# A hybrid encoder layer on eight cores: how the first tiles are loaded, the token order of the first gate and up products, and the bank layout of one 64-token down product

## The diff under test

Tiles 0 to 16 are loaded one by one; tile t is issued once tile t - 4 has landed, tile 4 also once the second half of the first gate weights has landed, and tile 12 once the first down weights have. The first two chunks of the first item are computed in two halves of 256 tokens (`first_units`): tiles 0 and 1 for both chunks, with the transposes of tiles 2 and 3 in between, then tiles 2 and 3; all four transposes had stood ahead of the first matmul. In `down`, tile 16 (64 tokens) writes both column halves into one bank, partitions 0 to 63 and 64 to 127, with the two halves alternating inside the loop over chunks; the number of matmuls is the same, and VectorE reads its part from there.

```diff
--- before.py
+++ after.py
@@ -250,7 +250,7 @@
         pg, pu, pd = [B1, B2], [B3, B4], [B5, B6, B7]
 
 
-        l_idf = sem("l_idf"); l_xt = [sem(f"l_xt{i}") for i in range(4)]; l_x = [sem(f"l_x{i}") for i in range(5)]; l_gb = sem("l_gb")
+        l_idf = sem("l_idf"); l_xt = [sem(f"l_xt{i}") for i in range(4)]; l_gb = sem("l_gb")
         l_wga = sem("l_wga"); l_wua = sem("l_wua")
         l_wg = [sem(f"l_wg{i}") for i in range(2)]
         l_wu = [sem(f"l_wu{i}") for i in range(2)]
@@ -370,16 +370,16 @@
                 e.dma_start(out=gb[:], in_=src.partition_broadcast(128)).then_inc(l_gb, 16)
 
             e.dma_start(out=idf[:], in_=ident_d).then_inc(l_idf, 16)
-            for t in range(4):
-                e.dma_start(out=xres[:, t, :], in_=x_in[t * 128:(t + 1) * 128, :]).then_inc(l_xt[t], 16)
-                if t == 0:
+            for t in range(NT):
+                if t == 1:
                     gain(0, n_ffn1)
-            for g in range(1, 4):
-                if g == 2:
-                    w.wait_ge(l_wu[0], 16)
-                e.dma_start(out=xres[:, 4 * g:4 * g + 4, :],
-                            in_=x_in[g * 512:(g + 1) * 512, :].rearrange("(t p) d -> p t d", p=128)).then_inc(l_x[g], 16)
-            e.dma_start(out=xres[0:64, 16, :], in_=x_in[2048:2112, :]).then_inc(l_x[4], 16)
+                if t == 4:
+                    w.wait_ge(l_wg[0], 16)
+                if t == 12:
+                    w.wait_ge(l_wd[0], 16)
+                w.wait_ge(l_xt[t % 4], 16 * (t // 4))
+                e.dma_start(out=xres[0:rows_of(t), t, :],
+                            in_=x_in[t * 128:t * 128 + rows_of(t), :]).then_inc(l_xt[t % 4], 16)
             e.dma_start(out=memt[:], in_=mem_in.rearrange("(t p) d -> p t d", p=128)).then_inc(l_mem, 16)
             for tt, dd in ((lb2, lb2_d), (gn, gn_d)):
                 e.dma_start(out=tt[:], in_=dd).then_inc(l_sm, 16)
@@ -789,6 +789,29 @@
                 xnT, wgs, wus, wds, sg, hT = ffn_mem[p]
                 nb = (NBF1, NBF2)[p]
 
+                def first_units():
+                    norm_T(NBF1)
+                    norm_T(NBF1 + 1)
+                    for half in range(2):
+                        cols = slice(256 * half, 256 * half + 256)
+                        w.wait_ge(s_xTc, NBF1 + 2 * half + 2)
+                        for fi in range(2):
+                            w.wait_ge(l_wga, 16)
+                            for k in range(KC):
+                                mm = e.matmul(pg[fi][:, cols], lhsT=wgs[0][:, k, fi * 128:(fi + 1) * 128], rhs=xnT[0][:, k, cols],
+                                              start=(k == 0), stop=(k == KC - 1))
+                            if half == 1:
+                                mm.then_inc(s_pg, 1)
+                            w.wait_ge(l_wua, 16)
+                            for k in range(KC):
+                                mm = e.matmul(pu[fi][:, cols], lhsT=wus[0][:, k, fi * 128:(fi + 1) * 128], rhs=xnT[0][:, k, cols],
+                                              start=(k == 0), stop=(k == KC - 1))
+                            if half == 1:
+                                mm.then_inc(s_pu, 1)
+                            if half == 0:
+                                norm_T(NBF1 + 2 + fi)
+                    norm_T(NBF1 + 4)
+
                 def gate_up(i):
                     gi, b = ITEMS[i]
                     gf = FG[gi][1]
@@ -797,7 +820,7 @@
                     nxt = FT[b + 1] if gi == 0 and b < 4 else []
                     k_w = 16 * (3 * p + gi // 2 + 1)
                     w.wait_ge(s_xTc, nb + FT[b][-1] + 1)
-                    for fi in range(gf):
+                    for fi in range(2 if p == 0 and i == 0 else 0, gf):
                         u = p * UA + U[i] + fi
                         if gi == 0 and fi < 2:
                             w.wait_ge(l_wga, 16 * (p + 1))
@@ -838,14 +861,25 @@
                     w.wait_ge(s_h, p * UA + U[i + 1])
                     for ti, t in enumerate(FT[b]):
                         rows = rows_of(t)
+                        if t == 16:
+                            w.wait_ge(s_xa, d - 2)
+                            for fi in range(gf):
+                                for dh in range(2):
+                                    mm = e.matmul(pd[d % 3][dh * 64:(dh + 1) * 64, :], lhsT=hT[i % 2][:, fi, ti * 128:ti * 128 + 64],
+                                                  rhs=wds[s][:, fi, dh * 512:(dh + 1) * 512], start=(fi == 0), stop=(fi == gf - 1))
+                                    if fi == gf - 1:
+                                        mm.then_inc(s_pd, 1)
+                            continue
                         for dh in range(2):
-                            w.wait_ge(s_xa, d - 2)
+                            w.wait_ge(s_xa, d - 1 if d == p * XA + DN[i] + 1 and b == 0 and gi > 0 else d - 2)
                             for fi in range(gf):
                                 mm = e.matmul(pd[d % 3][0:rows, :], lhsT=hT[i % 2][:, fi, ti * 128:ti * 128 + rows],
                                               rhs=wds[s][:, fi, dh * 512:(dh + 1) * 512], start=(fi == 0), stop=(fi == gf - 1))
                             mm.then_inc(s_pd, 1)
                             d += 1
 
+                if p == 0:
+                    first_units()
                 gate_up(0)
                 for i in range(NI):
                     if i + 1 < NI:
@@ -1247,8 +1281,6 @@
                 else:
                     attn_o(a, 1)
 
-            for t in range(4):
-                norm_T(NBF1 + t)
             ffn(0)
             conv()
             pairs(4)
@@ -1325,7 +1357,7 @@
 
                 def sq(t):
                     if p == 0:
-                        w.wait_ge(l_xt[t] if t < 4 else l_x[t // 4], 16)
+                        w.wait_ge(l_xt[t % 4], 16 * (t // 4 + 1))
                     square(nb + t, t)
 
                 def cp(t):
@@ -1716,7 +1748,8 @@
                             w.wait_ge(s_pd, d + 1)
                             if gi >= 1:
                                 w.wait_ge(s_xa, d - 33)
-                            e.scalar_tensor_tensor(out=xres[0:rows, t, dh * 512:(dh + 1) * 512], in0=pd[d % 3][0:rows, :], scalar=0.5,
+                            part = pd[(d - dh) % 3][dh * 64:(dh + 1) * 64, :] if t == 16 else pd[d % 3][:, :]
+                            e.scalar_tensor_tensor(out=xres[0:rows, t, dh * 512:(dh + 1) * 512], in0=part, scalar=0.5,
                                                    in1=xres[0:rows, t, dh * 512:(dh + 1) * 512], op0=ALU.mult, op1=ALU.add).then_inc(s_xa, 1)
                             d += 1
```

## The program it belongs to

```python
def swiglu(x, w_gate, w_up, w_down):
    return (jax.nn.silu(x @ w_gate) * (x @ w_up)) @ w_down

def encoder_layer(x, conv_buf, s0, mk, mv, lb, w):
    x = x + 0.5 * swiglu(rms_norm(x, w['ffn1_norm']), ...)      # D_MODEL 1024, D_FF 2816
    z = rms_norm(x, w['mix_norm']) @ w['w_in']
    ...                                                          # conv group, HGRN2 group
    x = x + jnp.concatenate([y_conv, y_hgrn], axis=-1) @ w['w_out']
    x = x + mem_attend(rms_norm(x, w['xattn_norm']), mk, mv, w['xattn_wq'], w['xattn_wo'])
    x = x + 0.5 * swiglu(rms_norm(x, w['ffn2_norm']), ...)
    return x, new_buf, new_s
```

## Where the time went without the edit

| | before |
|---|---|
| time, median of 3 runs | 1671.15 us (1670.34 to 1672.14) |
| profiled execution: own time, span of the slowest core | 1669.91 us, 1668.3 us |
| spans of the 8 cores | 1661.6 to 1668.3 us |
| busy: PE, PEld, DVE, ACT, POOL | 91%, 47%, 50%, 34%, 12% |
| chain that ended last: PE, DVE, DMA, issue | 77%, 6%, 5%, 4% |
| DMA busy in the first two of 40 slices | 9 and 9 tenths, 201 and 220 GB/s |

### Its profile

The page is one execution under the profiler, slowest core; times in us unless marked ns, Lnnn a source line. Parts: engine busy times, 40 slices in busy tenths (PEclk is TensorE's granted clock), DMA queues, the critical chain, the costliest instruction groups (busy, mean ns, idle before and its releaser), DMA issues.

```text
span 1668.3 us, 26350 instructions; the slowest of 8 cores (1661.6 to 1668.3 us)
## 1 busy us (share of the span) xinstructions
PE 1512.7 (91%) x9124; PEld 776.3 (47%) x9124; DVE 835.7 (50%) x1298; ACT 563.0 (34%) x1067; POOL 195.8 (12%) x315
## 2 busy tenths in 40 slices
PE   4899999999999878767899798899999999999996
PEld 2454455544544444543444344354454544444543
DVE  2454333353446746443666656476553434444457
ACT  4421212222112333355666664365531111111133
POOL 3210000000000211220111111121310000000012
PEclk9999999999999989788999899899999999999998
DMA  9925235656032663412332322942504020540014
GB/s 201 220 45 89 48 73 95 109 101 120 1 51 101 178 110 91 124 60 68 125 102 77 127 106 74 176 50 51 76 14 76 1 39 1 76 65 12 1 51 158
DMA packets 91969, 139.58 MB, mean 84 GB/s; under 512 B 15787, under 2 KB 65835, under 8 KB 90561
## 3 DMA queue, kind: packets, MB, share of 16 engines
q0 software_dynamic: 53488, 56.77, 23.6%
q1 hardware_dynamic: 38353, 81.12, 14.5%
HBM read 155.27 MB, written 37.15 MB: 115 GB/s over the span
## 4 chain that ended last, share of the span: by engine, by line
PE 77%; DVE 6%; DMA 5%; issue 4%; ACT 4%; SPq 2%; POOL 2%; DVEq 0%; ACTq 0%; POOLq 0%
PE ps_ta L808 9%; PE ps_tb L808 9%; PE ps_tc L821 9%; PE ps_td L821 9%; PE ps_tg L844 6%; PE ps_tf L844 6%; PE ps_te L844 6%; DMA sb_wu_f<-w1u 2%; PE ps_tT L753 2%; DMA sb_xres<-x2d 1%; PE ps_tc L1196 1%; PE ps_tc L1002 1%; SPq L441 1%; PE ps_tb L1002 1%; PE ps_ta L885 1%
## 5 line engine op out<-in xcount | busy, mean ns | idle before, releaser
L1350 ACT ACTIVATE sb_sg_f<-ps_ta 128x512 f32<-128x512 f32 (+2 forms) x110 | 57.5, 522 | 466.5 <-PE ps_ta L808 463.9
L1679 DVE TENSOR_TENSOR sb_hT_f<-sb_sg_f,ps_td 128x512 bf16<-128x512 f32 (+2 forms) x110 | 65.3, 593 | 236.4 <-PE ps_td L821 236.4
L808 PE MATMUL ps_ta<-sb_xnT_f,sb_wg_f 128*128 128x512 bf16 (+2 forms) x880 | 178.8, 347 | 4.1 <-ACT sb_xnT_f L1296 2.7
L1679 DVE TENSOR_TENSOR sb_hT_f<-sb_sg_f,ps_tc 128x512 bf16<-128x512 f32 (+2 forms) x110 | 65.3, 594 | 233.9 <-PE ps_tc L821 229.4
L821 PE MATMUL ps_tc<-sb_xnT_f,sb_wu_f 128*128 128x512 bf16 (+2 forms) x880 | 175.8, 343 | 3.2 <-DMA sb_wu_f<-w1u 2.4
L808 PE MATMUL ps_tb<-sb_xnT_f,sb_wg_f 128*128 128x512 bf16 (+2 forms) x880 | 175.1, 342 | 0.0
L821 PE MATMUL ps_td<-sb_xnT_f,sb_wu_f 128*128 128x512 bf16 (+2 forms) x880 | 175.0, 342 | 0.0
L844 PE MATMUL ps_tg<-sb_wd_f,sb_hT_f 128*128 128x512 bf16 (+1 forms) x500 | 130.2, 379 | 3.1 <-DVE sb_xres L1719 3.0
L844 PE MATMUL ps_tf<-sb_wd_f,sb_hT_f 128*128 128x512 bf16 (+1 forms) x500 | 130.1, 379 | 0.8 <-DVE sb_xres L1719 0.2
L844 PE MATMUL ps_te<-sb_wd_f,sb_hT_f 128*128 128x512 bf16 (+1 forms) x496 | 129.3, 379 | 1.0 <-DVE sb_xres L1719 0.4
L1350 ACT ACTIVATE sb_sg_f<-ps_tb 128x512 f32<-128x512 f32 (+2 forms) x110 | 57.5, 522 | 193.8 <-PE ps_tb L808 192.4
(11 more groups left out here) (308 smaller groups left out, 1978.8 us busy)
## 6 DMA issues: line engine op xcount, KB each, us to landing
sb_xres<-x1d SPq DMA_DIRECT2D x16, 512.0 KB, 3.4
y_out<-sb_yb SPq DMA_DIRECT2D x16, 512.0 KB, 2.7
x2d<-sb_xres SPq DMA_DIRECT2D x14, 512.0 KB, 2.6
sb_xres<-x_in SPq DMA_DIRECT2D x3, 2048.0 KB, 19.2
x1d<-sb_xres SPq DMA_DIRECT2D x3, 2048.0 KB, 6.7
sb_wd_f<-w1d POOLq DMA_DIRECT2D x5, 1024.0 KB, 16.4
sb_wd_f<-w2d POOLq DMA_DIRECT2D x5, 1024.0 KB, 9.8
sb_wg_f<-w1g POOLq DMA_DIRECT2D x4, 1024.0 KB, 16.1
```

The lines of the kernel that those rows point to most:

```text
L808: mm = e.matmul(pg[u % 2][:, 0:n], lhsT=wgs[s][:, k, fi * 128:(fi + 1) * 128], rhs=xnT[b][:, k, :], start=(k == 0), stop=(k == KC - 1))
L1350: e.activation(out=sg[u % 2][:, 0:n], in_=pg[u % 2][:, 0:n], func=AF.Silu).then_inc(s_sg, 1)
L1679: e.tensor_tensor(out=hT[i % 2][:, fi, 0:n], in0=sg[u % 2][:, 0:n], in1=pu[u % 2][:, 0:n], op=ALU.mult).then_inc(s_h, 1)
```

## Measured

Run time stayed within half a per cent, down by 0.35%.

The changed kernel takes 1665.14 us, the median of 7 executions (six from 1663.21 to 1669.14, one at 1770.14), against 1671.2 us for the kernel before, timed beside it. The ratio is 0.9965, with a 95% interval of 0.9952 to 0.9977. The forecast was 1662.3 us, with a range of 1657 to 1667.

What follows compares the result with a forecast made beforehand. TensorE was taken to bound both feed-forward steps, busy 91% of the span, with loads setting its pace only in the first 57 us. The sum 1671.15 - 8.8 (pairs) + 0 (start) gave about 1662.3 us, between 1657 and 1667.

Steps and rivals of the forecast that it cites:

- The pairs: Tile 16's down product in both feed-forward steps: its 88 matmuls overlap as 44 pairs at 0.216 us, saving 9.5 us, 8.8 net.
- the very end: Last item of tile 16's down product: most of its 0.86 us is given back, as two VectorE additions follow the last matmul.
- the old product: Sign for overlap: the product at L1217, already in the new form, starts its 16 matmuls 0.18 us apart, within 2.7 us.
- The start: First loads: the token wait goes and a wait for weights replaces it, 0 us, give or take 5.
- the wait for tokens: At the start, the chain's wait for the tokens of tiles 8 to 11, until 52.6 us: its 14.85 us go.
- a wait for the second up weights: At the start, tiles 4 to 11 compete with these weights, which then land between 38 and 45 us instead of 37.7.

## Afterwards

### Why the prediction was right in its sum and wrong in a step

**The main cause.** The kernel went from 1671.2 to 1665.1 us, and what the change gains in the code that it touches comes from one thing: the two 512-column halves of the 64-token tile now run at the same time on TensorE. Its 88 matmuls keep the engine busy for 11.8 us instead of 23.1. The stretch from the first down matmul to the convolution stage fell from 501.6 us to between 497.1 and 497.5, the one with the second feed-forward step from between 504.1 and 504.6 to between 500.1 and 500.6: 4.2 and 3.9 us on the mean. With the new bank layout alone both stretches were the same as with the whole change; with the new loads and token halves alone both stayed as before; with tile 15's product put between the two halves, in the same one bank, TensorE was busy with them for 23.5 us and both stretches were back, at 502.1 and 505.5.

**The pairs: right, a little too large.** I forecast 44 pairs at 0.216 us, 9.5 us, less 0.7 at the very end: 8.8. The two stretches gave 8.1. Half of the pairs are worth 4.75 us. The stretch with the second step gave 3.9, about that less what its end was to give back. The stretch with the first step gave 4.2: a wait of 1.31 us for a bank goes at its end, but the next transposes wait 3.25 us for VectorE, 1.04 before. What I left out comes behind that wait: on five of the eight cores the granted clock is then 0.50 to 0.60, eight matmuls are busy for 3.05 to 3.62 us instead of 1.89, and 1.7 to 2.9 us are lost, most of them in the stretch that follows. That the old product already ran in such pairs I read from matmuls that start 0.18 us apart against 0.216; this shows pairs only with the granted clock beside it, 0.58 there, at which a single one would take 0.37. The Trainium skill, page TensorEngine Tiling (Array Packing), section Key Properties, says that tiles of the array operate independently and can load weights and multiply in parallel. The trace agrees, with 11.8 us for 88 matmuls of 379 to 403 ns each.

**What the argument left out: the bank.** I counted the overlap only. With the halves in two banks as before, but in different partitions, they started within 0.03 us of each other, and yet 3 of the 4 us in the first stretch and 2 of the 4 in the second were lost: a pair that needs two of the three banks waits for VectorE to empty the second, 5.0 us in sum. One bank for both is, in this kernel, a condition of most of the gain and not a detail.

**The start: the step that failed.** I said that the wait for tokens would go and that a wait for the second up weights would take its place, because tokens would compete with them: 0 us, give or take 5. The size held by luck (the first down matmul came 1.6 us later on the mean, 68.2 us against 66.6), and the mechanism did not. I put the landing of those weights at 38 to 45 us; they landed at 29.4, and no core waited for them. I also counted the 14.85 us that the load of tiles 8 to 11 took as a wait that would go, though TensorE stood still for only 3.57 us of it. What came in its place is another wait: TensorE, which starts its first product 5 us earlier than before, stands still for 8.1 us because tile 4 is issued only when the third weight piece has landed (25.4 us) and takes 9.56 us to land. Gating tile 4 on the piece before cut this wait to 3.5 us and brought the first down matmul to 65.1 us, though 2.6 us came back as a wait further on, in the end for tile 7; that kernel took 1658.5 to 1660.9 us. I had looked at which transfer competes with which, and not at the first tile that the new gate holds.

**From the stretches to the time.** The sum of 1671.15 - 8.8 + 0 took it that what each core gains the slowest gains too. The mean core gained 7.7 us (1664.8 to 1657.1), the slowest 4.7, and the median time 6.1. Stretch by stretch, the slowest core came to the first down matmul 0.6 us earlier and gained 4.1 and 4.3 us in the two feed-forward stretches, but its middle, which the change does not touch, took 4.3 us more. That middle took 590.6 to 594.2 us over the eight cores before and 580.8 to 598.3 after. Of the 17.5 us between the extreme cores, 11.1 arise where tokens are loaded again for the attention: one core waits 8.4 us there and the other not, and the granted clock is 0.88 against 1.00. Why this wait differs between the cores was not tested.

It also blurs the new start's own worth. That part alone brought no earlier first down matmul, and yet took 1661.0 to 1667.6 us against 1665.1 to 1672.1 for the kernel before, by a middle that was 7.4 us shorter on the mean. On the mean core the bank layout alone gained 7.0 us (1655.6 against 1662.6), the start alone 5.4 (1657.2) and the whole change 7.7 beside its own kernel before: the parts do not add up, and why the start alone shortens the middle stays open. So the whole time, without the stretches, would not have told the two parts apart.

### What to carry to other kernels

Two products with 64 weight columns each, put into partitions 0 to 63 and 64 to 127 of one bank, one behind the other, took the time of one here (eight matmuls in 1.05 us, as four before); with another product between them the gain was gone, and with a second bank to wait for most of it. When loads are gated behind others, look for the first consumer that the gate delays, and read its wait in the trace before pricing bandwidth. With eight cores, a gain that every core has reaches the measured time only as far as the slowest core's other stages let it; compare stretches between fixed instructions, of which two here repeated within 1.6 us from core to core, mostly within 0.5, where the times varied by several. And look behind a wait that grew: here the matmuls that followed it ran at half the clock on half of the cores.

### What the runs showed of the hardware that was not expected

The overlap does not need the two halves to alternate in the program: with all four chunks of one half ahead of the other's, the 88 matmuls still took 12.0 us of TensorE, against 11.8 with the halves in turn. So a later matmul starts beside an earlier one of the other half, with others between them in the program.

A change between products with 128 and 64 weight columns costs about 0.1 us: four matmuls of 512 columns advance TensorE by 0.86 us in a row of equal ones, and by 0.97 where the shape changes. The Trainium skill, page TensorEngine Tiling (Array Packing), section Key Properties, says that changing the tiling mode drains TensorE. The 0.1 us agree with that; no run shows the drain itself. With two changes more per item, the kernel in which tile 15's product stands between the two halves was 0.5 and 1.2 us slower than the kernel before in the two stretches.

A wait of a few microseconds can cost twice. Behind a wait of 3.25 us at the end of the first step five of eight cores had a granted clock of 0.50 to 0.60, and three had 1.00; behind the wait of 1.04 us in the kernel before, the same matmuls ran at full speed on all eight, 1.89 us.
